# Casts of x ahead of evictions, the first block in two halves among the value products, and two low parts on GpSimd

## What was changed

The load of wav and of the first tile of x goes in two pieces, not four. Weight block 0 is loaded ahead of the second tile of x, block 1 behind the sixth. ScalarE casts x a tile ahead of the evictions, all casts done before the last three evictions, which now stand behind the high parts of A11 and A22. The value products rotate through four banks, not two. Block 0 is done half after value tile 4 and half after value tile 7. The low parts of T3 and T4 are made on GpSimd, behind the first group's weight sums. Later in the kernel, one weight split on GpSimd waits until six low parts of y are done.

```diff
-            for i in range(4):
-                ks = slice(2 * i, 2 * i + 2)
+            for i in range(2):
+                ks = slice(4 * i, 4 * i + 4)
                 sp.dma_start(wavraw[:, ks, :], A["wav"][:, ks, :]).then_inc(up_in[i], 16)
                 sp.dma_start(xraw[:, 0, ks, :], A["xT"][:, 0, ks, :]).then_inc(up_in[i], 16)
+            load_w(0, 0)
             for t in range(1, NT):
                 sp.dma_start(xraw[:, t, :, :], A["xT"][:, t, :, :]).then_inc(x_in[t], 16)
-                if t in (1, 3):
-                    load_w(t // 2, t // 2)
+                if t == 5:
+                    load_w(1, 1)
...
-            for n in range(N_IP):
+            def t_lo(i):
+                k = IT_ORDER[i]
+                pool.wait_ge(xh_ok, NT + i + 1)
+                pool.tensor_tensor(itl[k][:, :, :, :], itr[k][:, :, :, :], ith[k][:, :, :, :].bitcast(F32), ALU.subtract).then_inc(ti_sum, 1)
+
+            in_sums(0)
+            t_lo(2)
+            t_lo(3)
+            for n in range(1, N_IP):
                 in_sums(n)
...
             split_ring(NT + 10, 1)
+            pool.wait_ge(ysp_l, 6)
             with pool.Fori(NT + 11, B_OUT // 2) as i:
...
-            for t in range(NT):
+            def x_hi(t):
...
                 cp(xh[:, :, t * P:(t + 1) * P], xraw[:, t, :, :]).then_inc(xh_ok, 1)
+
+            def av_evac(t):
                 act.wait_ge(av_mm, t + 1)
-                cp(vtok[:, t, :], ps[4 + t % 2][:, 0:P])
-                cp(ba[:, t, :], ps[4 + t % 2][:, P:AVW]).then_inc(av_out, 1)
+                cp(vtok[:, t, :], ps[4 + t % 4][:, 0:P])
+                cp(ba[:, t, :], ps[4 + t % 4][:, P:AVW]).then_inc(av_out, 1)
+
+            x_hi(0)
+            for t in range(5):
+                x_hi(t + 1)
+                av_evac(t)
+            x_hi(6)
+            x_hi(7)
...
-            in_hi(0, "A11", "A22", "A12", "S1", "S2")
+            in_hi(0, "A11", "A22")
+            for t in range(5, NT):
+                av_evac(t)
+            in_hi(0, "A12", "S1", "S2")
...
             t_lo(1)
-            t_lo(2)
             in_lo(0, "S4", "S3")
-            t_lo(3)
...
-            for t in range(NT):
+            def av(t):
                 if t:
                     pe.wait_ge(x_in[t], 16)
-                if t >= 2:
-                    pe.wait_ge(av_out, t - 1)
+                if t >= 4:
+                    pe.wait_ge(av_out, t - 3)
...
+            def project_first(h):
+                if h == 0:
+                    pe.wait_ge(w_ready, 1)
+                pe.wait_ge(xl_ok, 4 * h + 4)
+                sl = slice(h * HALF, (h + 1) * HALF)
+                for k in range(KT):
+                    last = three(ps[h][:, :], ring2h[0][:, k, :], ring2l[0][:, k, :], xh[:, k, sl], xl[:, k, sl], k == 0, k == KT - 1)
+                last.then_inc(uni_mm, 1)
...
-            project(0, 0, 0, 2)
+            for t in range(5):
+                av(t)
+            project_first(0)
+            for t in range(5, NT):
+                av(t)
+            project_first(1)
             for n in range(N_IP):
                 in7(n)
```

More of the change, by code:

```diff
@@ L1146, in up_split @@
                 else:
-                    act.wait_ge(up_in[n % 4], 32 + 16 * (n // 4 + (n % 4 > 1)))
+                    act.wait_ge(up_in[n % 4], 32 * (n % 4 < 2) + 16 * (n // 4 + (n % 4 > 1)))
                     cp(slh[UP_SLOT[n % 4]][:, :, :], wraw[n % 4][:, :, :]).then_inc(up_hi, 1)
@@ L1786, in w_adds @@
                 for n in (2 * q, 2 * q + 1):
-                    dve.wait_ge(up_in[n % 4], 32 + 16 * (n // 4 + (n % 4 > 1)))
+                    dve.wait_ge(up_in[n % 4], 32 * (n % 4 < 2) + 16 * (n // 4 + (n % 4 > 1)))
                 tt(w["S1"], w["S3"], w["A22"], ALU.add).then_inc(tx_sum, 1)
@@ L1951, in three, with project @@
                 return mm(outp, ll, rh, start=False, stop=stop)
-            for t in range(NT):
+            def av(t):
                 if t:
                     pe.wait_ge(x_in[t], 16)
-                if t >= 2:
-                    pe.wait_ge(av_out, t - 1)
+                if t >= 4:
+                    pe.wait_ge(av_out, t - 3)
                 for k in range(KT):
-                    if t == 0 and k % 2 == 0:
-                        pe.wait_ge(up_in[k // 2], 32)
-                    last = mm(ps[4 + t % 2][:, 0:AVW], xraw[:, t, k, :], wavraw[:, k, :], start=(k == 0), stop=(k == KT - 1))
+                    if t == 0 and k % 4 == 0:
+                        pe.wait_ge(up_in[k // 4], 32)
+                    last = mm(ps[4 + t % 4][:, 0:AVW], xraw[:, t, k, :], wavraw[:, k, :], start=(k == 0), stop=(k == KT - 1))
                 last.then_inc(av_mm, 1)
-            def project(b, s, banks, lag, part=None, start_wait=True):
+            def project_first(h):
[6 more added lines that the diff above has]
+                last.then_inc(uni_mm, 1)
+            def project(b, s, banks, lag):
                 for h in range(2):
@@ L1968, in project @@
                         pe.wait_ge(w_ready, b + 1)
-                    if isinstance(b, int) and b == 0:
-                        pe.wait_ge(xl_ok, 4 * h + 4)
                     if b == B_DZ and h:
@@ L1983, in in7 @@
                     if n == 0 and xk in IT_ORDER:
-                        pe.wait_ge(xl_ok, NT + IT_ORDER.index(xk) + 1)
+                        if xk in ("T1", "T2"):
+                            pe.wait_ge(xl_ok, NT + IT_ORDER.index(xk) + 1)
+                        else:
+                            pe.wait_ge(ti_sum, 4 + IT_ORDER.index(xk) - 1)
                     if i == 0 and n == 0:
```

## The program it belongs to

```python
proj = x @ w_in[l]
aq, ak, av, dqkv, dbeta, da, dz, gates = jnp.split(proj, SPLIT_POINTS, axis=-1)
...  # attention on aq, ak, av; gated DeltaNet on dqkv, dbeta, da, dz
merged = gate_a * (y_attn @ w_branch_attn[l]) + gate_b * (y_dn @ w_branch_dn[l])
x = layer_norm(DEEPNORM_ALPHA * x + merged @ w_out[l], ln1_g[l], ln1_b[l])
h = jnp.square(jax.nn.relu(x @ w_up[l]))
x = layer_norm(DEEPNORM_ALPHA * x + h @ w_down[l], ln2_g[l], ln2_b[l])
```

## Where the time went without the edit

| what | value |
|---|---|
| time, median of 3 runs | 1427.79 us (1427.43 to 1428.86) |
| the profiled execution: time, span | 1428.31 us, 1426.5 us |
| TensorE (PE) busy | 1403.1 us, 98% |
| VectorE (DVE), ScalarE (ACT), GpSimd (POOL) busy | 978.0, 575.3, 271.6 us |
| granted TensorE clock, mean | 0.998 |
| TensorE busy in 0 to 10, 10 to 20, 40 to 50, 50 to 60 us | 5.04, 8.61, 6.89, 9.49 us of 10 |
| VectorE busy in 20 to 30, 30 to 40, 40 to 50 us | 7.49, 9.96, 10.00 us of 10 |
| VectorE begins the sums of x | 28.43 us |
| each of the four low parts of these sums on VectorE | 2.29 us |

### Its profile

How to read it: one execution, slowest core, us unless ns; L and a number is a source line. 1 busy time by engine, 2 the same in 40 slices (tenths; PEclk the granted TensorE clock), 3 DMA queues, 4 the chain that set the end, 5 groups by cost and what they waited for, 6 DMA issues and landing times.

```text
span 1426.5 us, 22319 instructions
## 1 busy us (share of the span) xinstructions
PE 1403.1 (98%) x8474; PEld 1153.5 (81%) x8474; DVE 978.0 (69%) x1788; ACT 575.3 (40%) x1254; POOL 271.6 (19%) x293
## 2 busy tenths in 40 slices
PE   8899999999999999999999999999999999999997
PEld 7788887878888888778888888888888888888885
DVE  5989954666666666365618798666764777777778
ACT  4655532333332332242203345555454544444540
POOL 4323334314341333233730000000000000000000
PEclk9999999999999999999999999999999999999999
DMA  6233263442344322133451235333444975556422
GB/s 209 74 119 118 91 204 98 116 122 72 97 112 127 98 75 89 56 118 138 173 206 69 79 133 192 136 136 138 159 163 165 354 221 181 163 162 186 126 72 118
DMA packets 114710, 195.01 MB, mean 137 GB/s; under 512 B 27760, under 2 KB 60592, under 8 KB 112304
## 3 DMA queue, kind: packets, MB, share of 16 engines
q1 hardware_dynamic: 105680, 174.21, 36.8%
q10 hardware_dynamic: 8928, 19.40, 3.6%
HBM read 135.84 MB, written 57.74 MB: 136 GB/s over the span
## 4 chain that ended last, share of the span: by engine, by line
PE 93%; DVE 5%; issue 1%; DMA 0%; POOL 0%; ACT 0%; SPq 0%; ACTq 0%; DVEq 0%; POOLq 0%
PE ps L2044 16%; PE ps L2419 6%; PE ps L2420 6%; PE ps L2421 6%; PE ps L1949 6%; PE ps L2404 6%; PE ps L2402 6%; PE ps L1951 6%; PE ps L2403 6%; PE ps L1950 6%; PE ps L2112 4%; PE ps L2002 3%; PE ps L2004 3%; PE ps L2003 3%; PE ps L2052 2%; PE ps L2193 1%
## 5 line engine op out<-in xcount | busy, mean ns | idle before, releaser
L2419 PE MATMUL ps<-thi,shi 128*128 128x512 f32 x416 | 161.9, 389 | 0.1
L2420 PE MATMUL ps<-tlow,shi 128*128 128x512 f32 x416 | 161.8, 389 | 0.0
L2421 PE MATMUL ps<-thi,slow 128*128 128x512 f32 x416 | 161.8, 389 | 0.0
L2044 PE MATMUL ps<-xh,ring2l 128*128 128x512 f32 x304 | 124.7, 410 | 0.0
L2044 PE MATMUL ps<-xl,ring2h 128*128 128x512 f32 x304 | 123.6, 407 | 0.0
L2044 PE MATMUL ps<-xh,ring2h 128*128 128x512 f32 x304 | 122.4, 403 | 0.0
L858 ACT ACTIVATE thi<-b 128x512 fp32r<-128x512 f32 x104 | 65.5, 630 | 106.4 <-PE ps L2421 106.4
L1840 DVE TENSOR_TENSOR tlow<-b,thi 128x512 fp32r<-128x512 f32 x104 | 71.8, 690 | 51.8 <-ACT thi L858 51.7
L2419 PEld LDWEIGHTS ps<-thi,shi 128*128 128x128 f32 x416 | 78.1, 188 | 16.8 <-issue 0.5
L2420 PEld LDWEIGHTS ps<-tlow,shi 128*128 128x128 f32 x416 | 78.1, 188 | 16.1
L2421 PEld LDWEIGHTS ps<-thi,slow 128*128 128x128 f32 x416 | 78.1, 188 | 16.1
(11 more groups left out here) (430 smaller groups left out, 3576.8 us busy)
## 6 DMA issues: line engine op xcount, KB each, us to landing
raw<-in_wblk SPq DMA_DIRECT2D x55, 512.0 KB, 3.6
sraw<-hpark SPq DMA_DIRECT2D x104, 256.0 KB, 2.8
hpark<-hq SPq DMA_DIRECT2D x16, 1024.0 KB, 4.6
b<-in_wblk SPq DMA_DIRECT2D x64, 256.0 KB, 3.7
wraw<-in_wblk SPq DMA_DIRECT2D x30, 512.0 KB, 4.0
hpark<-hq SPq DMA_DIRECT2D x16, 768.0 KB, 4.9
park<-ub ACTq DMA_DIRECT2D x40, 256.0 KB, 2.0
park<-cacc ACTq DMA_DIRECT2D x12, 512.0 KB, 3.3
```

The costliest lines, as they stand in the source:

```text
L2044: ins = mm(ps[h][:, :], w, x_, start=(r == 0), stop=(r == 23))
L2419: mm(outp, shi[s][:, ts], thi[m][:, :], start=first, stop=False, skip_group_check=True)
L2420: mm(outp, shi[s][:, ts], tlow[m][:, :], start=False, stop=False, skip_group_check=True)
L2421: return mm(outp, slow[s][:, ts], thi[m][:, :], start=False, stop=final, skip_group_check=True)
```

## A guess before measuring

TensorE was taken to bound the kernel (1403.1 us busy of 1426.5), leaving only its idle time to win: 3.6 - 0.4 + 0.6 = 3.8 us less, from 1427.8 to 1424.0, shaded to 1424.3 us, range 1422.0 to 1427.6.

## Measured

About level: a run takes 0.35% more time than it did.

The kernel became slower: 1432.79 us median (1430.43 to 1433.68, 6 runs) beside 1427.61 us (1426.43 to 1428.86, 6 runs); the ratio is 1.0035, 95% interval 1.0023 to 1.0046. That is 5.2 us more where 3.5 us less was forecast. The profiled execution took 1433.09 us with a span of 1431.3 us, 4.8 us above the span of before.

The account below looks back on a forecast made before the run.

Parts of the forecast that it names:

- 0.3 us set aside for GpSimd: Whole kernel: forecast shaded from 1424.0 to 1424.3 us, as GpSimd may give a little back.
- that unlikely branch: First group's end: VectorE shuts GpSimd out, its low parts take over 10 us each, ending near 1433 us; chance of slower 0.09.
- First term: First group of seven products: stalls of 1.6 us (low part of A12) and 2.0 us (evicted half) all come back.
- Second term: Start: weight block ahead of x's second tile costs up to 1.4 us, four fewer issues return about 1; loss 0.4 us.
- Third term: Later low parts of y: holding back GpSimd's weight split returns about 0.6 of the 1.6 us TensorE waits.

## Looking back

### Why the prediction was wrong

**The main cause.** The products of the first group run on sums of x (T1 to T4) and sums of weight pieces (S1 to S4), and each needs the low parts of both. The two low parts that the change gives to GpSimd, those of T3 and T4, hold VectorE up exactly when it owes TensorE the low part of T2. TensorE waits 8.5 us for it and then runs one product largely at a granted clock of 0.50, 1.6 us more. With these two low parts back on VectorE and everything else of the change kept, the kernel took 1422.35 us, 10.4 us less than the 1432.79 us of the whole change and 4.4 us less than the kernel before; with nothing but these two low parts moved, the kernel before went from 1426.75 to 1435.35 us.

**The failed step: the direction of the contention.** The prediction had it that moving two low parts off VectorE's queue relieves it by 2.29 us each, and saw the danger only for GpSimd, which might be shut out by VectorE, as one of its 512-element sums had been before (6.29 us in place of 1.29 us). The trace shows it mainly the other way: an operation of VectorE that takes 0.68 us took 5.08 us and one of 2.28 us took 6.58 us, 8.7 us lost, while GpSimd's pair ran in 11.56 us, about 2.5 us above the 9.1 us that it took when it was started later. (The 5.2 us for each alone, estimated as four times 1.29 us, was too much: 4.50 and 4.61 us.) The sum had no term for VectorE being held, only 0.3 us set aside for GpSimd. The time given for that unlikely branch, near 1433 us, was about the time measured, but by luck, as the mechanism was the other one: not the last two products were late, but the fourth.

The trace of the kernel before showed the hold already. VectorE's timeline there, and a line of GpSimd's:

```profile
31.73 3.37 DVE L1383 TENSOR_TENSOR itrT<-xraw 128x2048 f32<-128x2048 f32 x1
35.02 1.78 DVE L1367 TENSOR_TENSOR ipA11l<-raw,ipA11h 128x512 fp32r<-128x512 f32 x1
36.73 2.28 DVE L1386 TENSOR_TENSOR itrT<-xraw,itrT 128x2048 f32<-128x2048 f32 x1
...
41.25 0.69 DVE L1367 TENSOR_TENSOR ipA22evenl<-raw,ipA22evenh 128x512 fp32r<-128x512 f32 x1
```

```profile
32.91 3.34 POOL L784 TENSOR_TENSOR ipS3r<-raw,raw 128x512 f32<-128x512 f32 x1
```

While GpSimd made weight sums of 512 elements, until 36.25 us, a VectorE sum took 3.37 us and a low part 1.78 us; with GpSimd idle they took 2.28 and 0.69 us. That is 1.1 us more for each, whatever its length, and it bore on a move that gives GpSimd instructions four times as long.

**It is a hold for a whole instruction, not shared bandwidth.** With GpSimd's low parts cut into quarters, each VectorE instruction of that stretch became 1.0 to 1.1 us longer, the short ones as much as the long one, and the wait for T2 fell from 8.5 to 2.0 us. With GpSimd's work uncut but begun later, two VectorE operations of 0.18 us were recorded with 4.59 and 4.43 us; the first of them reads one SBUF operand only, so the hold is not confined to operations on two.
The Trainium skill's page "SBUF — State Buffer" (section "Who interferes with whom") says that VectorE and GpSimd share a port pair under an exclusive lock, kept for the full instruction, with the loser blocked rather than slowed, and counts a VectorE instruction with two SBUF inputs among those that contend. These traces agree for the low parts, which are differences of two SBUF operands: 0.68 us became 5.08 us.
The page "GPSIMD Engine Reference" of the Trainium skill (section "Elementwise — side-by-side cycle accounting") lists a two-input add of 2048 float32 elements at 4497 ns on GpSimd and 2293 ns on VectorE. The traces agree, for a difference in place of a sum: 4.50 and 4.61 us for the two low parts when GpSimd started them late, 2.28 us on VectorE.

**A second price of the same move, hidden behind the first.** In GpSimd's program the next group's weight sum S1 stands behind the low parts; in ScalarE's, the eviction copy that the product S3 x T3 needs stands behind the cast of S1; TensorE waits for the copy. When the wait for T2 was taken away by starting GpSimd's low parts later, or cut to 2.0 us by making them in quarters, the time fell only to 1430.7 us, with 6.7 and 5.4 us of wait on this way. Putting the copy ahead of the cast did nothing in the changed kernel (1432.68 us) and helped only with quarters (1428.93 us, where this wait was gone). The prediction named late sums of the next group as a risk, but not that ScalarE's order carries them into the present group.

**First term, 3.6 us of stalls in the first group back: right in itself.** The old waits, for an evicted half and for the low part of A12, are gone in the changed kernel. With the low parts on VectorE, the group of seven took 20.29 us in place of 23.66 us, 3.4 us less. VectorE began the sums of x at 25.16 us in the changed kernel and at 21.21 us in the one with the low parts back, 28.43 us before; about 23 us was forecast. That the casts ahead of the evictions did this fits the traces, but no run tried them alone.

**Second term, a loss of 0.4 us at the start: wrong in sign.** The second tile of x released TensorE at 9.78 us in place of 11.39 us, though a weight block goes ahead of it, and the first group starts 1.4 us earlier (at 33.8 to 37.2 us in the six profiles with the new start, at 37.9 and 38.1 us in the two with the old one). Two parts of the term were off. The four issues fewer are worth more than the 1 us counted: the tile's load is issued at 3.08 us in place of 4.51 us, although the block's stands ahead of it, now at 2.61 us in place of 4.98 us. And the block ahead of the tile, priced at up to 1.4 us, cost nothing that can be seen: the tile was there 6.7 us after its issue, 6.9 us before. The weight block itself was there at 8.62 us in place of 12.78 us.

**Third term, 0.6 us from GpSimd's later weight split: nothing seen.** The split did move, from 0.6 us after VectorE began these low parts (614.07 us) to 4.9 us after (622.22 us), but TensorE waits 1.6 us for the low parts of y before and after. No row stood behind the 0.6 us.

**The rest of the change without the move.** With the two low parts on VectorE it gained 4.4 us, near the 3.8 us of the sum. That is in part luck: some 3.4 us are the group's stalls, and a start that gained where a loss was counted stands in for a third term that gave nothing.

**What stays open.** In the kernel before, GpSimd's sum of 6.29 us was passed by several VectorE instructions in a row; in the changed kernel GpSimd, ready at 39.75 us, came through at the first end of a VectorE instruction (41.88 us). What decides the order in which two waiting engines take their turns was not tried.

### What to carry to other kernels

Moving work from a busy VectorE to an idle GpSimd was not free for VectorE here. Price it, at the most, as the length of one GpSimd instruction added to each VectorE instruction that meets it, and keep such work away from the stretch in which TensorE waits for VectorE. Cut in pieces it cost one piece per VectorE instruction (here 1.1 us in place of 4.4 us). Before such a move, look in the trace at hand for VectorE operations of one size with two lengths, one beside GpSimd and one without it. Then follow what stands behind the moved work in GpSimd's program through the programs of the other engines to TensorE, since a removed wait may only uncover the next one.

### What the runs showed of the hardware that was not expected

An instruction that is held by the other engine is recorded as busy: VectorE shows 10.00 us busy of 10 between 40 and 50 us in the changed kernel, with only three instructions in it. Only its length against the same operation elsewhere (5.08 us, 0.68 us) tells.

The same 64 records of the value products took 10.63 us in the changed kernel's profiled execution and 7.68 us in that with the low parts on VectorE, whose program is the same up to there; in the first TensorE kept to 5 to 7 records in a microsecond until 16 us, in the second it did 11 from about 10 us on. The granted clock reads 1.00 in both from 10 to 20 us, so the rows do not show the reason. Single profiles of this kernel can therefore differ by 3 us at the start.
The Trainium skill's page "TensorE: Matmul & The Clock Gate" (Part 1) notes that the number of slow matmuls at the start of one and the same kernel varies from run to run; these two executions vary in that way too, though their rows show the full clock in both.
